# One VectorE operation for both halves of the mLSTM state update, one ScalarE operation for its scaling, and one step fewer in the head statistics

**Profiler page.** The page is one execution under the profiler, slowest core; times in us unless marked ns, Lnnn a source line. Parts: engine busy times, 40 slices in busy tenths (PEclk is TensorE's granted clock), DMA queues, the critical chain, the costliest instruction groups (busy, mean ns, idle before and its releaser), DMA issues.

```text
span 1749.4 us, 28319 instructions; the slowest of 8 cores (1723.5 to 1749.4 us)
## 1 busy us (share of the span) xinstructions
PE 1412.6 (81%) x8002; PEld 754.6 (43%) x8136; DVE 996.1 (57%) x2604; ACT 564.3 (32%) x982; POOL 341.7 (20%) x392
## 2 busy tenths in 40 slices
PE   2799898877989898878588888778667799988876
PEld 2454444433454454444245444444423355444443
DVE  0345556666646667665446575656645536666675
ACT  4423323323333333332333433333221433333300
POOL 4111223321201123211011111212101112222200
PEclk9988779988989999998789999988878899999998
DMA  9994819375500512526610363618169401240424
GB/s 200 138 195 93 116 53 172 53 186 193 197 33 1 91 14 79 115 96 118 224 57 7 26 110 24 112 18 130 51 95 215 159 13 9 84 91 1 107 93 103
DMA packets 95920, 169.46 MB, mean 97 GB/s; under 512 B 17637, under 2 KB 76621, under 8 KB 90139
## 3 DMA queue, kind: packets, MB, share of 16 engines
q1 hardware_dynamic: 45867, 141.92, 33.4%
q0 software_dynamic: 49904, 25.71, 12.6%
HBM read 150.43 MB, written 42.89 MB: 111 GB/s over the span
## 4 chain that ended last, share of the span: by engine, by line
PE 62%; DVE 14%; issue 10%; DMA 7%; ACT 5%; POOL 2%; DVEq 1%; SPq 0%; ACTq 0%; POOLq 0%; another core or an unknown queue 0%
PE ps L533 36%; PE ps L494 9%; PE ps L564 5%; DVE sb_yo L1047 3%; ACT sb_Cbf L797 2%; DMA sb_ycatT<-w_ada 2%; DMA sb_xsn<-x 2%; PE ps L597 2%; DMA y<-sb_yo 2%; PE ps L603 2%; DVE sb_Call L1155 1%; PE ps L552 1%; PE ps L507 1%; DVE sb_yv L915 1%; DVE sb_yv L911 1%
## 5 line engine op out<-in xcount | busy, mean ns | idle before, releaser
L533 PE MATMUL ps<-sb_hT,sb_hslot 128*128 128x512 bf16 (+1 forms) x2254 | 537.9, 389 | 55.3 <-DVE sb_qT L1092 30.6
L533 PEld LDWEIGHTS ps<-sb_hT,sb_hslot 128*128 128x128 bf16 x2304 | 223.3, 104 | 309.9 <-issue 141.1
L1329 POOL TENSOR_TENSOR sb_stt<-sb_stt,sb_mhalf 128x1 f32<-128x1 f32 x132 | 72.4, 548 | 979.8 <-DVE sb_stt L1167 931.5
L533 PE MATMUL ps<-sb_hT,sb_pslot 128*128 128x512 bf16 (+1 forms) x1110 | 255.3, 380 | 6.2 <-DMA sb_pslot<-scrP 1.7
L1135 DVE SCALAR_TENSOR_TENSOR sb_ycatT<-ps,sb_vecT,sb_gm 128x128 bf16<-128x128 bf16 x264 | 80.3, 344 | 176.1 <-PE ps L621 174.8
L779 ACT ACTIVATE sb_vaug<-ps 128x256 bf16<-128x256 f32 x132 | 50.6, 383 | 368.6 <-DVE sb_kw L1102 364.2
L533 PEld LDWEIGHTS ps<-sb_hT,sb_pslot 128*128 128x128 bf16 x1152 | 110.5, 103 | 124.5 <-issue 39.3
L564 PE MATMUL ps<-sb_hslot,sb_hT 128*128 128x256 bf16 x1056 | 143.7, 281 | 3.0 <-DVE sb_qT L1092 2.3
L494 PE MATMUL ps<-sb_hslot,sb_ycatT 128*128 128x512 bf16 x507 | 132.8, 417 | 12.2 <-DVE sb_yv L911 9.0
L494 PE MATMUL ps<-sb_pslot,sb_ycatT 128*128 128x512 bf16 x521 | 121.1, 384 | 4.5 <-DMA sb_pslot<-w_out 4.2
L564 PEld LDWEIGHTS ps<-sb_hslot,sb_hT 128*128 128x128 bf16 x1056 | 105.0, 101 | 43.2 <-issue 11.5
(11 more groups left out here) (206 smaller groups left out, 1917.3 us busy)
## 6 DMA issues: line engine op xcount, KB each, us to landing
sb_hslot<-scrH SPq DMA_DIRECT2D x12, 2560.0 KB, 21.5
sb_pslot<-scrP SPq DMA_DIRECT2D x18, 1024.0 KB, 13.2
sb_xpT<-x SPq DMA_DIRECT2D x34, 512.0 KB, 18.2
y<-sb_yo SPq DMA_DIRECT2D x33, 512.0 KB, 2.9
sb_xsn<-x SPq DMA_DIRECT2D x27, 512.0 KB, 10.1
sb_hslot<-w_in POOLq DMA_DIRECT2D x20, 512.0 KB, 29.1
scrH<-sb_hslot SPq DMA_DIRECT2D x4, 2560.0 KB, 11.2
scrP<-sb_pslot SPq DMA_DIRECT2D x6, 1024.0 KB, 8.6
```

The costliest lines, as they stand in the source:

```text
L533: ins = pe.matmul(banks[b][:, 0:gr.n], lhsT=W[:, kc, col:col + 128], rhs=hT[:, kc, gr.cols], start=kc == 0, stop=kc == 7)
L1329: pool.tensor_tensor(out=t[:, 12:13], in0=t[:, 11:12], in1=mhalf[:, 0:1], op=ALU.pow).then_inc(*did("pool_pow", "pow", *c))
```

**Timings so far.**

| what | before |
|---|---|
| time, median of 3 runs | 1790.69 us (1751.06 to 1895.17) |
| the profiled execution | 1750.98 us |
| its span, slowest core (core 2) | 1749.4 us |
| spans of the cores | 1723.5 to 1749.4 us |
| mean granted TensorE clock, slowest core, others | 0.905; 0.908 to 0.924 |
| TensorE busy | 1412.6 us (81%) |
| VectorE busy | 996.1 us (57%), 2604 instructions |
| ScalarE busy | 564.3 us (32%), 982 instructions |
| GpSimd busy | 341.7 us (20%) |
| chain that ended last, by engine | TensorE 62%, VectorE 14%, issue 10%, DMA 7%, ScalarE 5%, GpSimd 2% |

**Reference program.**

```python
def mlstm_block(carry, blk):
    ...
    num = jnp.einsum('bhts,bhsd->bhtd', S, v) + decay0[..., None] * jnp.einsum('bhtk,bhkv->bhtv', q, C0)
    nq = jnp.sum(S, axis=-1) + decay0 * jnp.einsum('bhtk,bhk->bht', q, n0)
    h = num / jnp.maximum(jnp.abs(nq), jnp.exp(-m))[..., None]
    ...
    C = dL[..., None, None] * C0 + jnp.einsum('bhs,bhsk,bhsv->bhkv', wL, k, v)
    n = dL[..., None] * n0 + jnp.einsum('bhs,bhsk->bhk', wL, k)
    return (C, n, mL), h

def head_layernorm(h):
    mu = jnp.mean(h, axis=-1, keepdims=True)
    hc = h - mu
    out = hc * lax.rsqrt(jnp.mean(hc * hc, axis=-1, keepdims=True) + EPS)
    ...
```

**Modification.** The two PSUM banks of the outer products become one tensor of two banks, and the state update of both halves is one VectorE operation over 2 x 257 elements, for prompts and samples. The scaling to Cbf is one ScalarE operation for prompts; for samples it stays in halves. In the head statistics, EPS goes into the copies from PSUM (its square root into nq, itself into exp(-2m)), so that the square and the maximum are one operation and the last one is a plain addition.

```diff
--- before.py
+++ after.py
@@ -327,7 +327,8 @@
     xsn = two("xsn", [128, D])
     ssx = sb("ssx", [128, 3, 9])
     gate_bc = sb("gate_bc", [128, D])
-    banks = [st.enter_context(nc.psum_tensor("ps%d" % i, [128, 512], F32)) for i in range(8)]
+    banks = [st.enter_context(nc.psum_tensor("ps%d" % i, [128, 512], F32)) for i in range(6)]
+    kvb = st.enter_context(nc.psum_tensor("kvb", [128, 2, 512], F32))
     adaw = [ycatT[:].rearrange("p a b -> p (a b)")[:, j * 8192:(j + 1) * 8192].rearrange("p (k n) -> p k n", n=1024) for j in range(2)] + [hslot[1][:, :, 0:1024]]
     stepb = [[b[:].rearrange("p a b -> p (a b)") for b in (qT[p], kT[p], gm[p], szp[p])] for p in range(2)]
 
@@ -600,7 +601,7 @@
             if p:
                 pe.wait_ge(*over("C", *p))
             for dc in range(2):
-                ins = pe.matmul(banks[6 + dc][:, 0:257], lhsT=kw[cc][:, dc * 128:(dc + 1) * 128], rhs=vaug[cc][:], start=True, stop=True)
+                ins = pe.matmul(kvb[:, dc, 0:257], lhsT=kw[cc][:, dc * 128:(dc + 1) * 128], rhs=vaug[cc][:], start=True, stop=True)
             ins.then_inc(*did("pe_kvm", "kvm", *c))
 
         def upds(mi, h, j):
@@ -609,7 +610,7 @@
             pe.wait_ge(*over("kw", *c))
             pe.wait_ge(*(over("Csj", mi, h, j - 1) if j else over("C", *chunk_before(c, 1))))
             for dc in range(2):
-                ins = pe.matmul(banks[6 + dc][:, 0:257], lhsT=kw[cc][of, dc * 128:(dc + 1) * 128], rhs=vaug[cc][of, :], start=True, stop=True)
+                ins = pe.matmul(kvb[:, dc, 0:257], lhsT=kw[cc][of, dc * 128:(dc + 1) * 128], rhs=vaug[cc][of, :], start=True, stop=True)
             ins.then_inc(*(did("pe_kvm", "kvmj", mi, h, j) if j < 3 else did("pe_kvm", "kvm", *c)))
 
         def tr(c):
@@ -793,8 +794,7 @@
                         ins = act.activation(out=Cbf_s(j, dc), in_=Cs[:, j, dc, :], func=AF.Identity, scale=dLbc[:, c[1], 8 + j:9 + j])
             else:
                 act.wait_ge(*over(*state_ready(c)))
-                for dc in range(2):
-                    ins = act.activation(out=Cbf[:, dc, :], in_=Call[:, c[1], dc, :], func=AF.Identity, scale=dLbc[:, c[1], ti:ti + 1])
+                ins = act.activation(out=Cbf[:], in_=Call[:, c[1]], func=AF.Identity, scale=dLbc[:, c[1], ti:ti + 1])
             ins.then_inc(*did("act_cb", "cb", *c))
 
         for what, *a in UNITS:
@@ -993,7 +993,7 @@
             nw, ndl = m.ntile * 4, 12 if m.samples else 8
             dve.tensor_copy(out=dLbc[:, :, 0:ndl], in_=banks[4][:, 128:176].rearrange("p (a b) -> p a b", b=12)[:, :, 0:ndl])
             dve.tensor_copy(out=wLT[:, 0:nw], in_=banks[4][:, 0:nw])
-            dve.tensor_copy(out=fl2T[:, 0:nw], in_=banks[4][:, 64:64 + nw]).then_inc(*did("dve_gate", "gc", mi))
+            dve.tensor_scalar(out=fl2T[:, 0:nw], in0=banks[4][:, 64:64 + nw], scalar1=EPS, scalar2=None, op0=ALU.mult).then_inc(*did("dve_gate", "gc", mi))
 
         def halo_in(m, g, tg):
             mi, gr, par = m.mi, m.groups[tg], PAR[(m.mi, g, tg)]
@@ -1140,8 +1140,7 @@
             c = (mi, h, 2, 0)
             dve.wait_ge(*(over("kvmj", mi, h, j) if j < 3 else over("kvm", *c)))
             dve.wait_ge(*over("cb", *c))
-            for dc in range(2):
-                ins = dve.scalar_tensor_tensor(out=Cs[:, j, dc, :], in0=Cs[:, j, dc, :], scalar=dLbc[:, h, 8 + j:9 + j], in1=banks[6 + dc][:, 0:257], op0=ALU.mult, op1=ALU.add)
+            ins = dve.scalar_tensor_tensor(out=Cs[:, j], in0=Cs[:, j], scalar=dLbc[:, h, 8 + j:9 + j], in1=kvb[:, :, 0:257], op0=ALU.mult, op1=ALU.add)
             ins.then_inc(*(did("dve_C", "Csj", mi, h, j) if j < 3 else did("dve_C", "C", *c)))
 
         def upd(c):
@@ -1151,20 +1150,16 @@
                 dve.wait_ge(*over("kvm", *c))
                 dve.wait_ge(*over("cb", *c))
                 dve.wait_ge(*over(*state_ready(c)))
-                for dc in range(2):
-                    ins = dve.scalar_tensor_tensor(out=Call[:, h, dc, :], in0=Call[:, h, dc, :], scalar=dLbc[:, h, ti:ti + 1], in1=banks[6 + dc][:, 0:257], op0=ALU.mult, op1=ALU.add)
-                ins.then_inc(*did("dve_C", "C", *c))
+                dve.scalar_tensor_tensor(out=Call[:, h], in0=Call[:, h], scalar=dLbc[:, h, ti:ti + 1], in1=kvb[:, :, 0:257], op0=ALU.mult, op1=ALU.add).then_inc(*did("dve_C", "C", *c))
             dve.wait_ge(*over("num", *c))
             dve.bn_stats(out=t[:, 0:6], in_=banks[5][:, 0:256]).then_inc(*did("dve_st", "st0", *c))
             dve.wait_ge(*over("st0", *c))
             dve.bn_aggr(out=t[:, 6:8], in_=t[:, 0:6])
-            dve.tensor_copy(out=t[:, 8:9], in_=banks[5][:, 256:257]).then_inc(*did("dve_st", "st1", *c))
+            dve.tensor_scalar(out=t[:, 8:9], in0=banks[5][:, 256:257], scalar1=EPS ** 0.5, scalar2=None, op0=ALU.mult).then_inc(*did("dve_st", "st1", *c))
             dve.wait_ge(*over("st1", *c))
-            dve.tensor_tensor(out=t[:, 9:10], in0=t[:, 8:9], in1=t[:, 8:9], op=ALU.mult).then_inc(*did("dve_st", "st2", *c))
+            dve.scalar_tensor_tensor(out=t[:, 9:10], in0=t[:, 8:9], scalar=t[:, 8:9], in1=fl2T[:, at:at + 1], op0=ALU.mult, op1=ALU.max).then_inc(*did("dve_st", "st2", *c))
             dve.wait_ge(*over("st2", *c))
-            dve.tensor_tensor(out=t[:, 10:11], in0=t[:, 9:10], in1=fl2T[:, at:at + 1], op=ALU.max).then_inc(*did("dve_st", "st3", *c))
-            dve.wait_ge(*over("st3", *c))
-            dve.scalar_tensor_tensor(out=t[:, 11:12], in0=t[:, 10:11], scalar=EPS, in1=t[:, 7:8], op0=ALU.mult, op1=ALU.add).then_inc(*did("dve_st", "st4", *c))
+            dve.tensor_tensor(out=t[:, 11:12], in0=t[:, 9:10], in1=t[:, 7:8], op=ALU.add).then_inc(*did("dve_st", "st4", *c))
 
         for what, *a in UNITS:
             m = MBS[a[0]] if a else None
```

**Predicted.** TensorE was taken to bound the kernel, with 62% of the chain; some 15 us from VectorE and 11 to 13 from ScalarE made 26 us, less a third given back, about 16 us off 1751: 1735 us, range 1712 to 1778.

**After the run.** Faster: a run takes 1.2% less time than it did.

| what | before | after |
|---|---|---|
| median (lowest to highest), 12 runs each | 1753.15 us (1746.36 to 1895.17) | 1750.84 us (1723.63 to 1769.67) |
| ratio to the kernel before, 95% interval | | 0.9876 [0.9829, 0.9922] |
| core 5: span, mean granted clock | 1727.0 us, 0.920 | 1705.9 us, 0.911 |
| core 5: TensorE busy; VectorE busy; ScalarE busy | 1406.1; 995.2; 564.3 us | 1416.8; 967.4; 540.5 us |
| core 5: TensorE idle (span less busy) | 320.9 us | 289.1 us |

The kernel became 1.24% faster, about 21.7 us of 1751 (13.7 to 29.9 by the interval), which is about 1729 us.

The account below looks back on a forecast made before the run.

Parts of the forecast that it names:

- within 2%: Whole kernel: the time stays within 2% of the kernel before, chance 0.73; faster by over 2% had 0.22, slower 0.05.
- VectorE and ScalarE make 14% and 5% of the chain, TensorE 62%, so most of the saving is hidden: Chain that ended last: of VectorE's 59 us saved, about a quarter, some 15 us, lie on the path.
- The single scaling saves 0.27 us: ScalarE's scaling to Cbf: one operation of 0.63 us replaces two taking 0.90 us, 35 us less over 128 chunks.
- On the path at 40 to 50 chunks: TensorE's waits for Cbf: 40 to 50 scaling pairs lie on the path, at 0.27 us each 11 to 13 us.
- The single update saves 0.18 us and the missing step 0.27 us: VectorE's state update and head statistics: together 0.45 us less a chunk, 59 us over 132 chunks.
- 26 us won, a third given back to other waits and to TensorE's clock: Whole kernel: 26 us from both engines, less a third for waits on qT, PT, transfers and clock, leaves about 16 us.
- The way in which it would have ended slower, a mean clock lower by 0.02: TensorE's denser stream lowers its clock, adding 31 us over 1412 us of matmuls, about 1766 us.

**Why the prediction was right, and where its terms were off.**

The change made the kernel 1.24% faster (ratio 0.9876, interval 0.9829 to 0.9922), which is about 1729 us; forecast was 1735 against 1751 us, a ratio of 0.991, with "within 2%" as the likeliest outcome. Both 1729 us and the median of 1750.84 us lie in the range of 1712 to 1778 us.

The main cause of the outcome: TensorE stands idle for work of the two other engines, in 50 of 128 chunks for Cbf and at some 40 places for what VectorE makes (PT, qT, hn), and both come to it sooner, each by its own wait. With ScalarE's scaling back in halves the kernel was still 0.66% faster than before, with both VectorE parts undone 0.47%. Among cores of like clock (0.916 to 0.925) the two alone were worth 13.2 and 7.8 us and the whole change 20.9. TensorE's wait for Cbf was 83.0 to 84.0 us on the eight cores with two scalings and one update, and 74.5 to 74.8 with one scaling and VectorE's parts undone.

- "VectorE and ScalarE make 14% and 5% of the chain, TensorE 62%, so most of the saving is hidden": right. ScalarE's busy time fell by 23.8 us on core 5 and 8.2 us of time came of it. VectorE's chunk work became about 0.34 us shorter, 45 us in 132 chunks (0.13 us in the update, 0.21 us in the statistics), and 11.6 us came of it, 0.26 of each microsecond; the forecast had taken about a quarter, from the chain's share over the busy share.
- "The single scaling saves 0.27 us": too much, it saves 0.18 us (0.90 to 0.72). The yardstick was a 512-element operation that reads PSUM and has no factor per partition (0.60 us); the scaling reads SBUF and multiplies each partition by a factor of its own. In the rows below, such an operand adds 0.08 us (0.674 against 0.597 us, 1.133 against 1.051 us) and SBUF in place of PSUM about 0.03 us (1.056 us for 1024 elements against 0.597 us for 512, less 0.43 us for the 512 more at 0.83 ns each, by which operations of 128 and 512 elements differ: 0.278 and 0.597 us). Together that gives 0.71 us, and 0.716 was measured. The Trainium skill, page "VectorE: DVE Perf Modes", section "The TRN2 errata — SBUF-src ops pay a fixed extra latency per instruction", gives ScalarE a larger fixed cost for a source in SBUF than for one in PSUM, 224 against 172 cycles at 1.2 GHz, an estimate of 43 ns; the trace agrees in direction with about 33 ns, which is the smaller part of what was missed.
- "On the path at 40 to 50 chunks": right. There were 50 waits for Cbf before, and 50 times 0.183 us (0.899 less 0.716) is 9.2 us, just what the wait lost.
- "The single update saves 0.18 us and the missing step 0.27 us": 0.13 and 0.21, and the same thing was left out. A factor per partition adds 0.06 us on VectorE (in the rows below 742 against 686 ns for 512 elements and 1284 against 1225 ns for 1024; in the statistics 219 against 159 ns for one column). The update has such a factor and its yardstick had none: 0.68 and 0.06 us are the 0.741 us measured. That the update reads PSUM matters little, for 512 elements from PSUM without the factor took 0.686 us. A step of the statistics went, but the one that took over its work has such a factor too and lasts 0.22 us in place of 0.16.
- "26 us won, a third given back to other waits and to TensorE's clock": the 26 us were too large for what the parts brought, 11.6 against 15 us and 8.2 against 11 to 13, and the third taken off was too large after that, since these 19.8 us are measured times, from which all that was given back is already gone, and the whole brought about 21.7. That the two errors cancelled down to 16 us is luck, and the interval of the measured gain, 13.7 to 29.9 us, is too wide to tell 16 from 20. In a single profile the give-back looks right: on core 5 TensorE's idle time fell by 31.8 us and its matmuls took 10.7 us longer at a granted clock of 0.911 after 0.920. But that the change lowered the clock isn't shown. The mean clock of all cores was 0.912 in the five executions of the changed kernel on which the ratio rests and 0.918 in the one profile of the kernel before. Beside the kernel before at 0.920, it was 0.918 with VectorE's parts alone, 0.920 with ScalarE's alone, and lowest, 0.915, with three steps more in the statistics, a kernel in which TensorE stands still more (340.1 us on core 5).
- The way in which it would have ended slower, a mean clock lower by 0.02, did not come: 0.918 to 0.912.

Operations of the kernel before, core 5, with and without a factor or an addend per partition (sb_sm, sb_ssx, sb_vecT and sb_ss hold one value per partition); behind the count stand busy us and the mean ns of one. The operations differ in function as well, but that costs little here: with the same operands ScalarE's identity, sigmoid and SiLU took 597, 595 and 597 ns for 512 elements, and VectorE's operations of both names 159 ns for one column.

```profile
L755 ACT ACTIVATE sb_kT<-ps 128x512 bf16<-128x512 f32 x64 | 38.2, 597 | 121.3 <-PE ps L533 121.3
L713 ACT ACTIVATE sb_yv<-ps,sb_sm 4x512 f32<-4x512 f32 x8 | 5.4, 674 | 19.3 <-PE ps L507 9.5 <-DMA y<-sb_yo 6.9 <-DVE sb_yo L929 2.8
L719 ACT ACTIVATE sb_yo<-sb_yo 4x1024 f32<-4x1024 f32 x4 | 4.2, 1056 | 0.4
L678 ACT ACTIVATE sb_qT<-sb_xsn 128x1024 bf16<-128x1024 f32 x7 | 7.4, 1051 | 6.3 <-DMA sb_xsn<-x 6.3
L683 ACT ACTIVATE sb_kT<-sb_xsn,sb_ssx 128x1024 bf16<-128x1024 f32 x7 | 7.9, 1133 | 0.0
L755 ACT ACTIVATE sb_kT<-ps 128x128 bf16<-128x128 f32 x8 | 2.2, 278 | 8.7 <-PE ps L533 8.7
```

```profile
L911 DVE TENSOR_TENSOR sb_yv<-ps,sb_gate_bc 128x512 f32<-128x512 f32 x66 | 44.1, 686 | 53.7 <-PE ps L494 53.6
L1077 DVE SCALAR_TENSOR_TENSOR sb_ycatT<-ps,sb_vecT,sb_szp 128x512 bf16<-128x512 f32 x64 | 47.5, 742 | 0.3 <-PE ps L552 0.3
L915 DVE TENSOR_TENSOR sb_yv<-sb_yv,sb_xpT 128x1024 f32<-128x1024 f32 x33 | 40.4, 1225 | 11.6 <-DMA sb_xpT<-x 5.9 <-DVE sb_yv L911 5.7
L929 DVE SCALAR_TENSOR_TENSOR sb_yo<-sb_yv,sb_ss,sb_gfin 128x1024 f32<-128x1024 f32 x33 | 42.4, 1284 | 47.9 <-POOL sb_ss L1316 46.9 <-issue 1.0
```

What more work costs was measured too. On ScalarE it costs more than the saving brought: among cores of like clock the single scaling, 23 us shorter in all, brought 7.8 us, 0.33 for each microsecond, while a kernel with one scaling more was 27.5 us slower (25.2 to 30.2) than one with the scaling in halves, for 56 us of delay, 0.49 for each, and TensorE waited for Cbf 60 times in place of 50. On VectorE the two are nearly alike: 45 us saved brought 13.2 us, 0.29 for each, and from both parts undone to three steps more, 58 us, it was 18.9 us (16.2 to 21.7), 0.33 for each. By the time of the slowest core the latter was 26 us, for there the mean clock fell too, from 0.920 to 0.915.

What stays open: how exactly the gain of VectorE divides between update and statistics. With the update alone in halves the ratio was 0.9862 (0.9753 to 0.9971), with the statistics alone as before 0.9922 (0.9873 to 0.997). Among cores of like clock the two kernels were 16.8 and 13.5 us faster than the kernel before, so both parts count, with about 4 and 7 us. Open is also why the mean clocks of the kernels differ.

**What to carry to other kernels.**

For work that is off the bounding engine, multiply what one operation saves by the number of waits of that engine which it ended, not by how often it runs: 50 waits, not 128 chunks, gave the measured 9.2 us. This was tried for one wait and a small saving; with much more work the number of waits itself rose, to 60. Take the duration of a merged operation from one of the same size with operands of the same kinds, a factor per partition above all, and in the same memory; the trace of the kernel before had such rows. A wait that names one engine may seem to hang on another's earlier work too; undoing the parts one at a time shows which of them moves it. Where the slowest core's time is too noisy to tell two kernels apart, compare the spans of cores of like clock.

**What the runs showed of the hardware.**

- An update that reads a PSUM tensor of two banks as one operand of 2 x 257 f32 elements cost nothing for crossing the bank: 741 ns for 514 elements and 474 ns for 257, 267 ns for 257 more. The Trainium skill, page "VectorE: DVE Perf Modes", same section as above, gives VectorE a clock of 0.96 GHz and, for sources in PSUM, one cycle an element beside a fixed part; 257 elements at that rate are 268 ns by estimate, and the trace agrees.
- Two like operations behind one another share part of their fixed time: two updates of 474 ns took 0.86 us together, two scalings of 500 ns 0.90 us. So merging them saved 0.12 and 0.18 us, less than the durations of single ones, added up, would suggest (2 x 474 less 741 is 207 ns, 2 x 500 less 715 is 285 ns).
- On VectorE, a dependent step of a single column occupies 0.26 us from start to start, though it is busy for only 0.15 or 0.16 us of it.
- A factor per partition read from SBUF made an operation longer by 0.06 us on VectorE (159 to 219 ns for one column, 1225 to 1284 ns for 1024), and an operand of that kind by 0.08 us on ScalarE (597 to 674 ns for 512 elements, 1051 to 1133 ns for 1024).
